# Keeping the last hidden state of a channel pair on GpSimd, behind the gate product, in a two-layer hybrid decoder step

**Trace summary.** The page is one execution under the profiler, slowest core; times in us unless marked ns, Lnnn a source line. Parts: engine busy times, 40 slices in busy tenths (PEclk is TensorE's granted clock), DMA queues, the critical chain, the costliest instruction groups (busy, mean ns, idle before and its releaser), DMA issues.

```text
span 511.9 us, 8332 instructions; the slowest of 8 cores (506.5 to 511.9 us)
## 1 busy us (share of the span) xinstructions
PE 424.9 (83%) x2312; PEld 198.8 (39%) x2312; DVE 395.1 (77%) x501; ACT 306.0 (60%) x442; POOL 257.0 (50%) x315
## 2 busy tenths in 40 slices
PE   2667477898887896878888999979979999999991
PEld 1233133343333343333444455434435455444440
DVE  2737959999999999999979756876875775787565
ACT  5369689989988987886865332324644542443322
POOL 0456758867677758666667502333430641232131
PEclk9978788899999998989989989999989999999996
DMA  7999999978952233321325432722213322322185
GB/s 237 247 180 218 187 208 169 176 153 124 223 185 97 88 126 124 124 92 73 120 87 146 143 124 78 230 100 83 83 43 123 105 83 83 104 83 83 42 277 202
DMA packets 30868, 69.77 MB, mean 136 GB/s; under 512 B 2435, under 2 KB 15747, under 8 KB 30806
## 3 DMA queue, kind: packets, MB, share of 16 engines
q1 hardware_dynamic: 19350, 57.17, 33.6%
q0 software_dynamic: 11472, 12.06, 17.1%
HBM read 63.64 MB, written 18.36 MB: 160 GB/s over the span
## 4 chain that ended last, share of the span: by engine, by line
PE 42%; DVE 21%; issue 13%; DMA 11%; POOL 7%; ACT 5%; DVEq 1%; SPq 1%; POOLq 0%; ACTq 0%
PE PG L303 13%; PE PO L470 10%; PE PA L303 8%; DMA W_in<-a_w_in 7%; DVE WK L733 6%; DMA HG<-a_w_in 3%; PE PR L328 3%; DVE WK L759 3%; DVE ST L766 2%; PE PO L276 2%; DVE WK L797 2%; POOL HG L1083 2%; PE PG L380 2%; DVE WK L723 2%; ACT L552 2%
## 5 line engine op out<-in xcount | busy, mean ns | idle before, releaser
L303 PE MATMUL PG<-UT,W_in 128*128 128x512 bf16 x512 | 127.3, 400 | 13.4 <-DMA W_in<-a_w_in 7.0
L303 PE MATMUL PA<-UT,W_in 128*128 128x512 bf16 x512 | 121.7, 393 | 1.6 <-DVE UT L717 1.6
L470 PE MATMUL PO<-W_out,HG 128*128 128x512 bf16 x464 | 104.9, 379 | 4.3 <-POOL HG L1083 3.9
L543 ACT ACTIVATE WK<-PG 128x1024 f32<-128x1024 f32 x32 | 32.8, 1024 | 96.1 <-PE PG L303 90.6
L303 PEld LDWEIGHTS PG<-UT,W_in 128*128 128x128 bf16 x512 | 51.8, 102 | 82.4 <-issue 29.5
L733 DVE SCALAR_TENSOR_TENSOR WK<-PA,VT,WK 128x511 f32<-128x511 f32 (+2 forms) x96 | 71.7, 747 | 12.6 <-ACT WK L534 5.5
L303 PEld LDWEIGHTS PA<-UT,W_in 128*128 128x128 bf16 x512 | 50.5, 101 | 60.1 <-issue 9.5
L1115 POOL COPY ST<-EXT 128x15 f32<-128x15 f32 x32 | 11.4, 360 | 111.9 <-ACT EXT L574 111.9
L470 PEld LDWEIGHTS PO<-W_out,HG 128*128 128x128 bf16 x464 | 44.4, 98 | 58.4 <-issue 7.9
L717 DVE TENSOR_TENSOR UT<-PO,VT 128x1024 bf16<-128x1024 bf16 x30 | 36.5, 1216 | 37.1 <-PE PO L276 36.9
L759 DVE TENSOR_TENSOR_SCAN WK<-WK,ST 128x512 f32<-128x512 f32 x32 | 43.4, 1398 | 3.6 <-DVE WK L749 3.6
(11 more groups left out here) (174 smaller groups left out, 655.6 us busy)
## 6 DMA issues: line engine op xcount, KB each, us to landing
XR<-x_p SPq DMA_DIRECT2D x34, 512.0 KB, 4.8
XN<-x_p SPq DMA_DIRECT2D x30, 512.0 KB, 4.2
x_p<-XR SPq DMA_DIRECT2D x16, 512.0 KB, 3.0
y_p<-XR SPq DMA_DIRECT2D x16, 512.0 KB, 2.9
W_in<-b_w_in POOLq DMA_DIRECT2D x4, 1024.0 KB, 17.9
W_in<-a_w_in POOLq DMA_DIRECT2D x2, 1024.0 KB, 29.3
W_out<-a_w_out POOLq DMA_DIRECT2D x2, 1024.0 KB, 36.3
W_out<-b_w_out POOLq DMA_DIRECT2D x2, 1024.0 KB, 15.0
```

The source lines that it names most:

```text
L303: last = e.matmul((PG if half else PA)[:, ci, :], lhsT=W_in[l][:, k, m * 128:(m + 1) * 128], rhs=ut[:, k, :], start=(k == 0), stop=(k == N ...
L470: last = e.matmul(bank[:, half, :], lhsT=hg[:, k, s * 128:(s + 1) * 128], rhs=W_out[l][:, k, half * 512:(half + 1) * 512], start=(k == 0), ...
L543: e.activation(out=SG[t % 2], in_=PG[:, :, :], func=AF.Silu).then_inc(act_sil, 1)
```

**Timings so far.**

| What | Value |
|---|---|
| Time, median of 3 runs | 512.22 us (511.63 to 546.01) |
| Profiled execution, its own time | 513.47 us |
| Its slowest core's span | 511.9 us |
| TensorE busy (PE) | 424.9 us, 83% |
| VectorE busy (DVE) | 395.1 us, 77% |
| ScalarE busy (ACT) | 306.0 us, 60% |
| GpSimd busy (POOL) | 257.0 us, 50% |
| Idle time of VectorE before `vmul` (L723) | none listed |
| `keep_h` (L766), 16 times | 152 ns shortest, 1550 ns median, 1955 ns longest |
| Its first and last start | 52.8 and 275.0 us |

**Computes.**

```python
def recurrent_layer(x, conv_buf, h0, pos, g, w_in, conv_w, conv_b, w_r, b_r, w_i, b_i, lam, w_out):
    u = rmsnorm(x, g)
    xb, gate = jnp.split(u @ w_in, 2, axis=-1)
    xc, new_buf = causal_conv(xb, conv_buf, conv_w, conv_b)
    hs, hT = rg_lru(xc, h0, pos, w_r, b_r, w_i, b_i, lam)   # h = a_t * h + b_t along the sequence
    y = (hs.astype(x.dtype) * jax.nn.silu(gate)) @ w_out
    return x + y, new_buf, hT.astype(x.dtype)
...
    def step(h, ab):
        a_t, b_t = ab
        h = a_t * h + b_t
        return h, h
```

**Change tried.**

`keep_h` leaves VectorE. GpSimd copies the same two columns, right behind each gate product, and counts them on a semaphore of its own, which takes the old one's place in every wait.

```diff
-        dve_hst = sem("dve_hst")
+        pool_hst = sem("pool_hst")
...
                 if t >= 2 and ci == 0:
                     e.wait_ge(pool_hg, t - 1)
-                    e.wait_ge(dve_hst, t - 1)
+                    e.wait_ge(pool_hst, t - 1)
                 e.activation(out=XC[t % 2][:, ci, :], in_=PA[:, ci, :], func=AF.Identity, scale=vcol(c, V_CW0 + 3),
...
                 if t >= 4:
-                    e.wait_ge(dve_hst, t - 3)
+                    e.wait_ge(pool_hst, t - 3)
...
-            def keep_h(t):
-                j = t % 4
-                e.wait_ge(dve_scan, 2 * t + 2)
-                h = XC[t % 2][:, :, T - 1:T]
-                e.tensor_tensor(out=HSTp[:, 2 * j:2 * j + 2, :], in0=h, in1=h, op=ALU.max).then_inc(dve_hst, 1)
...
                 for b in blocks(t)[-1:]:
                     ut(b)
-                if 0 < t <= NP:
-                    keep_h(t - 1)
...
                 e.tensor_tensor(out=HG[(t // 4) % 2][:, 2 * j:2 * j + 2, :], in0=XC[t % 2], in1=SG[t % 2],
                                 op=ALU.mult).then_inc(pool_hg, 1)
+                e.tensor_copy(out=HSTp[:, 2 * j:2 * j + 2, :], in_=XC[t % 2][:, :, T - 1:T]).then_inc(pool_hst, 1)
```

More of the change, by code:

```diff
@@ L446, in sample @@
                     e.wait_ge(pool_ho, 2 * NP)
-                    e.wait_ge(dve_hst, NP)
+                    e.wait_ge(pool_hst, NP)
                     e.wait_ge(dve_res, 29)
@@ L1249, in sample @@
                     e.wait_ge(pool_hg, NP - 1)
-                    e.wait_ge(dve_hst, NP - 1)
+                    e.wait_ge(pool_hst, NP - 1)
                     for st in range(STEPS):
```

**Outcome.** Run time went up by 2.1%.

| | Before | After |
|---|---|---|
| Time, median | 514.66 us (511.63 to 546.01, 4 runs) | 525.01 us (523.65 to 526.34, 4 runs) |
| Ratio to before | | 1.0206, 95% interval 1.0161 to 1.0251 |
| Span of the slowest core | 511.9 us (core 5) | 522.2 us (core 7) |
| VectorE busy | 395.1 us | 395.3 us |
| GpSimd busy | 257.0 us | 264.0 us |

The kernel is slower by 2.06%, or 10.6 us on 514.66. The interval lies above 1, so the loss is shown; it holds 1.02, so a loss of over 2% is not. One of the four runs before, 546.01 us, fell in a slower state of the chip, and the ratio and its interval leave it out. VectorE lost 16 instructions and is as busy as before.

The account below looks back on a forecast made before the run. A recurrent-layer step was taken to be as long as VectorE's work and waits. 512.2 us plus 11.8 us (8 x 1.05 = 8.4, and some six steps at perhaps 0.5) gave 524 us, with 8 chances in 10 between 512 and 529.

Parts of the forecast that it names:

- `keep_h`'s 1.55 us were a wait for GpSimd's product: VectorE's 128x2 keep_h lasts 1.54 us, 152 ns at its shortest, because GpSimd's gate product excludes it until 156.70.
- `vmul` would stall in its place: On VectorE, vmul would start near 155.2, stall until the gate product ends at 156.7, and end near 157.8 as before.
- the waiting `vmul` would go ahead of the new copy: At 156.7 vmul takes its turn before GpSimd's copy, which then takes about 1.15 us, against a median of 198 ns.
- the tap's delay: ScalarE's first tap would start near 157.95 instead of 156.85, and VectorE would wait about 1.05 us more.
- The sum: 8 steps losing 1.05 us each, 8.4 us, and some six others perhaps 0.5 each: 11 to 12 us in all.
- The odds: Chances for the whole kernel: faster by over 2% 0.05, within 2% 0.41, slower by over 2% 0.54.

**Why the prediction was right.**

The main cause, outright: behind the gate product GpSimd's small copy of the last h lost its turn to `vmul` (VectorE's multiplication of XC by a gate, both in SBUF), which VectorE already had waiting, and so took 1.18 us for 0.19 us of work. ScalarE's first convolution tap had to wait for that copy, and VectorE's further taps for the tap. VectorE's idle time before its taps rose from 5.5 to 16.4 us, and the kernel from 514.66 to 525.01 us. With the copy moved ahead of the product, still on GpSimd, the ratio to the kernel before was 1.0003; with the copy left where it is and only the tap's wait for it taken away (the copy then takes a constant, and no last h is kept) it was 1.0031.

How long VectorE takes from the start of a scan to the start of its taps for the next pair shows most of it. Each figure is the difference of two starts in one step of a timeline; each ratio is against the kernel before on the same chip. The squaring of TR is GpSimd's next instruction behind the copy:

| Kernel | Scan to taps, us | Against before | Ratio of times |
|---|---|---|---|
| before | 157.78 - 151.69 = 6.09 | | 1 |
| last h not kept, on neither engine | 158.43 - 152.39 = 6.04 | -0.05 | 0.9995 |
| copy behind the product, of a constant; the tap doesn't wait for it | 158.62 - 152.60 = 6.02 | -0.07 | 1.0031 |
| copy ahead of the product | 155.99 - 149.87 = 6.12 | +0.03 | 1.0003 |
| copy behind the product; `vmul` waits for it, and the squaring for `vmul` | 160.88 - 154.48 = 6.40 | +0.31 | 1.0061 |
| the change: `vmul`, then the copy, then the squaring | 161.88 - 154.76 = 7.12 | +1.03 | 1.0206 |
| copy behind the product; `vmul` waits for it, and the squaring gets in between | 168.54 - 160.54 = 8.00 | +1.91 | 1.0382 |

Point by point:

- That `keep_h`'s 1.55 us were a wait for GpSimd's product, and not work that could be taken off VectorE: right. With the last h not kept at all, `vmul` lasted 2.60 us in place of 1.21 and the time didn't move (ratio 0.9995, 0.9976 to 1.0013). The Trainium skill, "SBUF — State Buffer", section "Who interferes with whom", says that a VectorE instruction with two inputs in SBUF contends with a GpSimd instruction that reads SBUF, and that the lock which they contend for is exclusive. The traces agree: before the change the squaring takes 1887 ns alone and 2942 in the median, where it begins beside `vmul`.
- That `vmul` would stall in its place, and end about when it did: right. It ended at 160.85, 1.08 us behind the product's end; before, it was 157.85 against 156.70, 1.15 us.
- That the waiting `vmul` would go ahead of the new copy: right, in all 15 steps of the slowest core in which there is one; the sixteenth copy waited in the same way for a scan of layer 1. The copy was forecast at about 1.15 us and lasted 1.148 to 1.199 us. Made to go first, it took 0.19 us. On two other cores `vmul` once came later than the copy, and there the copy took 0.18 and 0.19 us in the changed kernel itself.
- That the tap's delay, and no other cost of GpSimd, would make the loss: right for the most of it. It was put at 1.05 us a step and measured 1.02 us of idle VectorE in the step shown. With the tap's wait for the copy taken away, 0.31% of the 2.06% was left, from 0.13 to 0.50; in the traces ScalarE waited 4.9 us for the squaring there, and 2.4 us in the kernel before (6 waits each, on two cores). Whether that makes the rest wasn't tested by itself.
- The sum: 8 steps that lose 1.05 us and some six that lose half of it gave 11 to 12 us; the ratio makes the loss 10.6 us, and its interval 8.3 to 12.9. The count behind it was wrong, and that it came so near is in part luck. Nearly every step pays in full: ScalarE waited for the copy in 14 steps and VectorE for the tap in 15. Over the first 14 steps of the two traces, the stretch from scan to taps grew in thirteen, by 0.52 to 1.32 us and 12.9 us together; in the second step it fell from 10.97 to 7.22 us. In that step VectorE's move to UT had waited for TensorE, and TensorE for the first projection's weights. TensorE had them at 61.00 us before and at 58.21 after, so the gain in this step comes from weights that were there earlier, and nothing shows that the change brought that.
- The odds: a loss of over 2% was given 0.54 and one within 2% 0.41. The ratio is 1.0206 with an interval from 1.0161 to 1.0251, so which of the two came true isn't settled.

The move to UT in the second step and TensorE's first matmuls with those weights, each before and then after:

```profile
69.47 1.22 DVE L717 TENSOR_TENSOR UT<-PO,VT 128x1024 bf16<-128x1024 bf16 x1 [4.09 <-PE PO L276]
67.24 1.20 DVE L717 TENSOR_TENSOR UT<-PO,VT 128x1024 bf16<-128x1024 bf16 x1
```

```profile
61.00 3.57 PE L303 MATMUL PG<-UT,W_in 128*128 128x512 bf16 x8 [7.03 <-DMA W_in<-a_w_in]
58.21 3.51 PE L303 MATMUL PG<-UT,W_in 128*128 128x512 bf16 x8 [3.12 <-DMA W_in<-a_w_in]
```

The two traces are of two cores. Over all eight cores of each trace the thirteen steps took 84.6 us before and 97.5 after in the median, 12.8 more; the second step took 6.9 to 11.0 us before and 7.2 to 9.2 after, so that wait differs from core to core. The same thirteen steps took 4.5 us more than before with `vmul` told to wait for the copy and the squaring for `vmul` (ratio 1.0061), and 20.0 us more with `vmul` alone told to wait (1.0382).

The expectation of one trial failed. With `vmul` told to wait for the copy I expected a ratio of 1.009 and measured 1.038: I had looked at two instructions in line where there were three. The squaring, issued right behind the copy, began 0.15 us ahead of `vmul` and held it for its 1.89 us, so that `vmul` lasted 2.82 us. With the squaring told to wait for `vmul` as well, the ratio was 1.0061.

**What to carry to other kernels.**

A tiny instruction that takes 1.55 us where its shortest takes 0.15 is waiting, not working; ask what takes over the wait before moving it, since here the next instruction did and nothing came back. Where two engines exclude each other, order decides the price: put the small operation that others wait for ahead of the long one, in a stretch where the other engine reads PSUM, and count everything that stands in line when the long one ends, on both engines.

**What the runs showed of the hardware.**

- At the end of a GpSimd product, a VectorE instruction with two SBUF inputs that had been waiting went ahead of GpSimd's next instruction, which was issued at that moment: in all 16 cases with the copy on the changed kernel's slowest core, 15 times `vmul` and once a scan of layer 1. With `vmul` told to wait for the copy, VectorE came only 0.15 us after GpSimd's next instruction, and waited out all 1.89 us of that one in the 11 steps where this was the squaring.
- Which of the two began first doesn't tell every case. With `vmul` told to wait for the copy, one `vmul` of the slowest core began 1.68 us ahead of the squaring, while GpSimd issued weight loads, and still ended 1.09 us after it, at 4.68 us. One more core shows the same in that step (4.67 us); on the other six `vmul` took 1.22 or 1.23 us there. The cause is open.
- A one-input GpSimd copy of 128x2 waits for such a VectorE instruction as a two-input GpSimd product does: 1.18 us against 0.19, where the squaring took 2.94 against 1.89.
- The move of a block from PSUM to UT ran beside GpSimd's product without a loss to either: 1.19 to 1.20 and 2.35 us in each of the steps shown, where a move away from the product took 1.22 us.
